# A differential-attention and Conformer block on 8 cores: two score bank sets and four probability buffers in the last head, five weight slots instead of three

**Trace summary.** One profiled execution on the slowest core, in us unless ns is written; L12 is line 12 of the kernel. 1 busy time (PEld: TensorE's weight loads), 2 busy tenths in 40 slices (PEclk: granted clock), 3 DMA queues, 4 the chain that ended last, 5 costly groups with the idle time before them and its releaser, 6 DMA issues. The chain is left out here.

```text
span 523.0 us, 8070 instructions; the slowest of 8 cores (516.1 to 523.0 us)
## 1 busy us (share of the span) xinstructions
PE 466.7 (89%) x3204; PEld 431.6 (83%) x3204; DVE 337.5 (65%) x448; ACT 258.3 (49%) x476; POOL 170.3 (33%) x118
## 2 busy tenths in 40 slices
PE   2396979997899999999999999999986988999993
PEld 2386969886789989989989988989975978999892
DVE  0267437578597786797777788765653343777944
ACT  2655644324544544554444454443444645776642
POOL 1657264015053213252212351311112123865123
PEclk9998879999699999999999999999999997999997
DMA  7987682034345022345122324120129572665501
GB/s 226 323 262 262 206 277 89 1 126 157 120 159 168 37 82 81 122 142 181 41 80 82 122 106 177 41 81 0 41 82 316 225 240 89 233 203 191 175 2 40
DMA packets 21205, 73.09 MB, mean 140 GB/s; under 512 B 2736, under 2 KB 4144, under 8 KB 21040
## 3 DMA queue, kind: packets, MB, share of 16 engines
q1 hardware_dynamic: 21168, 72.58, 40.9%
HBM read 72.05 MB, written 0.52 MB: 139 GB/s over the span
## 5 line engine op out<-in xcount | busy, mean ns | idle before, releaser
L316 PE MATMUL keep_ps<-at_wv_hi,at_h_hi 128*128 128x256 f32 x320 | 92.1, 288 | 1.0 <-ACT at_v L568 1.0
L316 PE MATMUL keep_ps<-at_wv_lo,at_h_hi 128*128 128x256 f32 x320 | 90.8, 284 | 0.0
L316 PE MATMUL keep_ps<-at_wv_hi,at_h_lo 128*128 128x256 f32 x320 | 90.7, 284 | 0.0
L595 ACT ACTIVATE at_prob<-keep_ps,at_peak 79x1280 f32<-79x1280 f32 x32 | 42.4, 1326 | 86.2 <-DVE at_peak L797 46.3
L797 DVE TENSOR_REDUCE at_peak<-keep_ps 79x1 f32<-79x1280 f32 x32 | 47.5, 1486 | 46.2 <-PE keep_ps L346 46.2
L722 POOL TENSOR_SCALAR at_prob<-at_prob,at_weight 79x1280 f32<-79x1280 f32 x16 | 21.4, 1335 | 170.4 <-DVE at_weight L806 170.1
L316 PEld LDWEIGHTS keep_ps<-at_wv_hi,at_h_hi 128*128 128x128 f32 x320 | 61.2, 191 | 1.9 <-ACT at_v L568 1.2
L316 PEld LDWEIGHTS keep_ps<-at_wv_hi,at_h_lo 128*128 128x128 f32 x320 | 62.2, 194 | 0.0
L316 PEld LDWEIGHTS keep_ps<-at_wv_lo,at_h_hi 128*128 128x128 f32 x320 | 61.1, 191 | 0.0
L307 PE MATMUL keep_ps<-at_h_hi,at_wk_hi 128*128 128x512 f32 (+1 forms) x192 | 50.8, 374 | 8.4 <-DVE at_h_lo L785 8.4
L1122 PE MATMUL keep_ps<-cf_h,cf_unit 128*128 128x158 f32 (+1 forms) x384 | 53.0, 298 | 3.9 <-ACT cf_h L1298 3.9
(11 more groups left out here) (187 smaller groups left out, 908.4 us busy)
## 6 DMA issues: line engine op xcount, KB each, us to landing
cf_unit<-in_w_f SPq DMA_DIRECT2D x40, 512.0 KB, 4.6
at_unit<-in_mod_t SPq DMA_DIRECT2D x32, 512.0 KB, 4.5
at_unit<-in_w_f SPq DMA_DIRECT2D x16, 512.0 KB, 3.6
st_xs<-in_x_t SPq DMA_DIRECT2D x8, 640.0 KB, 7.5
at_unit<-in_w_scale SPq DMA_DIRECT2D x8, 512.0 KB, 6.7
at_unit<-in_w_shift SPq DMA_DIRECT2D x8, 512.0 KB, 5.3
at_kv_raw<-in_w_k SPq DMA_DIRECT2D x8, 512.0 KB, 4.5
at_kv_raw<-in_w_v SPq DMA_DIRECT2D x8, 512.0 KB, 4.3
```

Source lines behind the costliest of these rows:

```text
L316: last = nc.tensor.matmul(out, h[:, kt, tok], w[:, kt // 4, cols], start=(kt == 0 and part == 0), stop=(kt == KT - 1 and part == 2))
L595: nc.scalar.activation(prob[0:QROWS, buf, :], ps[0:QROWS, 0:3, :].rearrange("p b n -> p (b n)")[:, 0:LT], ACT.Exp, bias=peak[0:QROWS, s:s ...
```

**Timings so far.**

| what | value |
|---|---|
| median of 3 runs | 527.67 us (523.28 to 533.36) |
| the profiled execution, its own time | 524.81 us |
| its span on the slowest core | 523.0 us |
| TensorE busy | 466.7 us, 89% |
| VectorE, ScalarE, GpSimd busy | 337.5, 258.3, 170.3 us |
| loaded by one core | 73.09 MB |
| one scale, shift, key or value unit; one piece of x | 512 KB; 640 KB |

**Task.**

```python
shift, scale, gate = jnp.split(silu_c @ mod_w[i] + mod_b[i], 3, axis=-1)
h = x * (1 + scale[:, None, :]) + shift[:, None, :]      # the same for ctx with c_ctx
w_q, w_k, w_v, w_z = jnp.split(w_in, [...], axis=1)
q = apply_rope((h @ w_q)...); k = apply_rope((h @ w_k)...); v = h @ w_v; z = h @ w_z
s = jnp.einsum('bhmqd,bhmkd->bhmqk', qb, k_all) * (ATT_DK ** -0.5)   # 8 heads, 2 maps, 1280 keys
p = jax.nn.softmax(s, axis=-1)
a = p[:, :, 0] - lam * p[:, :, 1]
o = jnp.einsum('bhqk,bhkd->bhqd', a, v_all)
y = (rms_norm(o, subln_g) * (1.0 - lambda_init) * jax.nn.silu(z)) @ w_out
x = layer_norm(DEEPNORM_ALPHA * x + gate[:, None, :] * y, ln_g[i], ln_b[i])
...  # then conformer_conv_mixer and a second layer_norm
```

**Change tried.** The last head gets a second set of score banks (3 to 5) for its odd scores and a fourth probability buffer; its z products move one score later and to banks 6 and 7; the copies of them follow. The exponential of the third score no longer waits for the first difference. The ring of weight units grows from three slots to five. In the second layer, where the semaphores of that ring serve ten slots, the first five slots instead of the first seven then have semaphores of their own. The scratch memory that the program sets aside for dynamic DMA becomes smaller, to make room.

```diff
--- before.py
+++ after.py
@@ -59,7 +59,8 @@
 EARLY_Z = 3
 LATE_Z = HEADS - EARLY_Z
 
-LAST_Z = [(3,), (4,), (5,), (6, 7)]
+LAST_Z = [(), (3,), (4,), (5, 6, 7)]
+LAST_COPIES = [(), (3,), (4,), (5, 6, 7)]
 
 KEY_STEPS = [(0, 1), (2, 3), (4, 5, 6), (7,)]
 
@@ -121,7 +122,7 @@
 
 def attention(nc, io, keep, ps, sems):
     UNITS, KV = unit_order(), kv_order()
-    RING = 3
+    RING = 5
     XS = 3
     at_unit = {u: n for n, u in enumerate(UNITS)}
     at_kv = {u: n for n, u in enumerate(KV)}
@@ -166,7 +167,7 @@
         with ExitStack() as early:
             e = Memory(nc, early, "st")
             xs = e.sb("xs", [P, XS, LT])
-        prob = m.sb("prob", [P, 3, LT])
+        prob = m.sb("prob", [P, 4, LT])
         a_t = m.sb("a_t", [P, 2, 3 * WIN])
 
         rope = keep.work.rearrange("p (a n) -> p a n", a=2)
@@ -222,6 +223,17 @@
         def scale_psum(kt):
 
             return ps[:, 2, 2 * kt:2 * kt + 2]
+
+        def score_banks(g, s):
+
+            at = 3 if g == HEADS - 1 and s % 2 == 1 else 0
+            return ps[0:QROWS, at:at + 3, :].rearrange("p b n -> p (b n)")[:, 0:LT]
+
+        def prob_of(g, s):
+            return prob[0:QROWS, s if g == HEADS - 1 else (0, 1, 1, 2)[s], :]
+
+        def late_z_psum(t):
+            return ps[:, 7 - t % 2, 0:WIN]
 
         def v_slot(p, tile):
             return (p * KEYT + tile) % VRING
@@ -338,10 +350,20 @@
                 if g == 0:
 
                     pe.wait_ge(v_copied, 3)
-            if 4 * g + s > 0:
+            last_head = g == HEADS - 1
+            if last_head and s == 1:
+
+                pe.wait_ge(q_copied, HEADS)
+                pe.wait_ge(v_copied, 3 * HEADS - 1)
+                pe.wait_ge(t_copied_act, 2 * g)
+                pe.wait_ge(t_copied_dve, 2 * g)
+            elif last_head and s > 1:
+                pe.wait_ge(exp_done, 4 * g + s - 1)
+            elif 4 * g + s > 0:
 
                 pe.wait_ge(exp_done, 4 * g + s)
-            for bank, at, n in ((0, 0, BANK), (1, BANK, BANK), (2, L, LC)):
+            base = 3 if last_head and s % 2 == 1 else 0
+            for bank, at, n in ((base, 0, BANK), (base + 1, BANK, BANK), (base + 2, L, LC)):
                 for first, q in ((True, q_a), (False, q_b)):
                     last = nc.tensor.matmul(ps[0:QROWS, bank, 0:n], q[:, mp, rows], k_s[:, mp, at:at + n],
                                             start=first, stop=not first)
@@ -392,6 +414,8 @@
                 between()
             if g > 0:
                 pe.wait_ge(normed, g)
+            if g == HEADS - 1:
+                pe.wait_ge(z_done, HEADS - 1)
             product_v(g, 0)
             transposes(g, 2)
 
@@ -509,12 +533,13 @@
                 mean(g - 1)
             for t in LAST_Z[s]:
 
-                if t < EARLY_Z + 2:
-                    pe.wait_ge(q_copied, HEADS)
+                if t == EARLY_Z:
                     pe.wait_ge(v_copied, 3 * HEADS)
+                elif t == EARLY_Z + 1:
+                    pe.wait_ge(normed, g)
                 else:
                     pe.wait_ge(z_done, t - 1)
-                window_product(ps[:, 5 + t % 2, 0:WIN], ("z", t), h_win).then_inc(z_ready, 1)
+                window_product(late_z_psum(t), ("z", t), h_win).then_inc(z_ready, 1)
         attend(g)
 
 
@@ -588,12 +613,10 @@
             if s == 0 and g > 0:
 
                 act.wait_ge(t_ready, 4 * g)
-            if s == 2:
+            if s == 2 and g < HEADS - 1:
 
                 act.wait_ge(diff_done, 2 * g + 1)
-            buf = (0, 1, 1, 2)[s]
-            nc.scalar.activation(prob[0:QROWS, buf, :],
-                                 ps[0:QROWS, 0:3, :].rearrange("p b n -> p (b n)")[:, 0:LT], ACT.Exp,
+            nc.scalar.activation(prob_of(g, s), score_banks(g, s), ACT.Exp,
                                  bias=peak[0:QROWS, s:s + 1],
                                  accum_out=total[0:QROWS, s:s + 1]).then_inc(exp_done, 1)
 
@@ -691,10 +714,10 @@
             exponential(g, s)
             if s == 0:
                 act.wait_ge(k_lo_done, 2 * HEADS)
-            for t in LAST_Z[s]:
+            for t in LAST_COPIES[s]:
                 act.wait_ge(z_ready, t + 1)
                 nc.scalar.activation(z_s[:, (t - EARLY_Z) * WIN:(t - EARLY_Z + 1) * WIN],
-                                     ps[:, 5 + t % 2, 0:WIN], ACT.Copy).then_inc(z_done, 1)
+                                     late_z_psum(t), ACT.Copy).then_inc(z_done, 1)
 
         act.wait_ge(z_done, HEADS)
         nc.scalar.activation(z_s[:, 0:LATE_Z * WIN], z_s[:, 0:LATE_Z * WIN], ACT.Silu).then_inc(late_silu, 1)
@@ -719,7 +742,7 @@
         def scale(g, i):
 
             pool.wait_ge(weighed, 4 * g + 2 * i + 2)
-            nc.gpsimd.tensor_scalar(prob[0:QROWS, 1 + i, :], prob[0:QROWS, 1 + i, :],
+            nc.gpsimd.tensor_scalar(prob_of(g, 2 * i + 1), prob_of(g, 2 * i + 1),
                                     weight[0:QROWS, i:i + 1], 1.0, ALU.mult, ALU.mult).then_inc(scaled, 1)
 
         nc.gpsimd.memset(mean_w[:], 1.0 / DV).then_inc(set_done, 1)
@@ -795,7 +818,7 @@
         def maximum(g, s):
             dve.wait_ge(s_ready, 4 * g + s + 1)
             nc.vector.tensor_reduce(peak[0:QROWS, s:s + 1],
-                                    ps[0:QROWS, 0:3, :].rearrange("p b n -> p (b n)")[:, 0:LT], AX.X, ALU.max,
+                                    score_banks(g, s), AX.X, ALU.max,
                                     negate=True).then_inc(peak_done, 1)
 
         def weigh(g, i):
@@ -809,9 +832,11 @@
         def difference(g, i):
 
             dve.wait_ge(scaled, 2 * g + i + 1)
-            nc.vector.scalar_tensor_tensor(out=prob[0:QROWS, i, :], in0=prob[0:QROWS, i, :],
+            if g == HEADS - 1 and i == 1:
+                dve.wait_ge(diff_done, 2 * g + 1)
+            nc.vector.scalar_tensor_tensor(out=prob[0:QROWS, i, :], in0=prob_of(g, 2 * i),
                                            scalar=inverse[0:QROWS, 2 * i:2 * i + 1],
-                                           in1=prob[0:QROWS, 1 + i, :], op0=ALU.mult,
+                                           in1=prob_of(g, 2 * i + 1), op0=ALU.mult,
                                            op1=ALU.add).then_inc(diff_done, 1)
 
         def key_rope(h):
@@ -1739,7 +1764,7 @@
             "edge": np.broadcast_to(np.stack([inside[:PAD], inside[PAD + OWN:]])[None], (P, 2, PAD)),
         }
         in_maps.append({**shared, **{k: np.ascontiguousarray(v) for k, v in own.items()}})
-    nc = bacc.Bacc("TRN2", target_bir_lowering=False, num_devices=1)
+    nc = bacc.Bacc("TRN2", target_bir_lowering=False, num_devices=1, dynamic_dma_scratch_size=1024)
     io = {k: nc.dram_tensor(f"in_{k}", v.shape, mybir.dt.from_np(v.dtype), kind="ExternalInput").ap()
           for k, v in in_maps[0].items()}
     out = nc.dram_tensor("out", (P, KT, OWN), F32, kind="ExternalOutput").ap()
```

**After the run.** The kernel now needs 1.8% less time.

The changed kernel takes 0.982 of the time of the kernel before (95% interval 0.977 to 0.987): 514.5 to 516.8 us against 523.2 to 527.7 us, about 9.4 us less. In these four executions of the changed kernel all cores ran at a granted TensorE clock near 0.97, but in the other five of nine, two or four cores ran near 0.92, which puts the median of all nine at 527.62 us (530.51 us over all ten of the kernel before).

The account below looks back on a forecast made before the run. Weight slots were taken to bound the front, the score relay the last head, TensorE most of the rest. 527.7 - 8 - 4 = 515.7, lowered to 515 us because the profiled execution was under the median; range 508 to 521.

Parts of the forecast that it names:

- the first stage: First 75 us: with five weight slots instead of three the DMA queue stays near its full rate; 8 us saved.
- the last head: Scores from 379.5 us: two bank sets and four buffers overlap scores with exponentials; first value product about 4 us sooner.
- the bet on more than 2%: Whole kernel: faster by over 2%, chance 0.60; within 2% 0.38, slower 0.02.
- The walk through the order of the last head: Last head, same durations in the new order: second difference ends near 397 us, 6 us sooner.
- The strongest way to the other side: Front held by GpSimd product, ScalarE sum, modulation and split: 2 us or less, last head 4, time 522; within 2%, 0.38.

**Why the prediction had the right direction and mis-sized both of its terms.**

The forecast was 12 us: 8 from the first stage and 4 from the last head. The kernel gained about 9.4 us, ratio 0.982 with an interval from 0.977 to 0.987, so the bet on more than 2% leaned the wrong way. The 514.5 to 516.8 us of the changed kernel lie beside the forecast of 515, but that is luck: the sum was subtracted from 527.7 us, where the executions it is compared with took 523.2 to 527.7, and two errors of opposite sign met in it. The first stage was put too high (8 us forecast, 5.0 measured), and the last head too low (4 us forecast, 8.1 measured), since the clock had no term in it.

**The main cause of the measured outcome is the second set of score banks in the last head; the ring of weight slots comes second.** With the new last head alone the kernel took 0.989 of the time before, with five weight slots alone 0.993. With the whole change but a single set of banks it took 0.995, and the last head was as long as ever (31.07 us from the first scores to the first output product, before 30.96). With the second set but only three probability buffers, on the same chip, it took 0.984, and first scores to first transposes 17.29 us, where the full change has 17.14 and the kernel before 23.25; the first value product came 0.8 us later than with four. The later z products were not tried apart from the second set.

**The term of the first stage was mis-sized: 8 us forecast, 5.0 us on the median core (78.6 to 73.6 us for the first query product, which ends that stage), 3.7 us of the time with the ring alone.** The mechanism, that the ring of weight slots holds the loads back, was right. The last shift unit was issued at 49.67 instead of 58.22 us and GpSimd began on it at 55.42 instead of 63.47 us on the core that was read. But that core was the slowest of eight, and its front was the latest: its first query product moved from 82.1 to 73.2 us, 8.9 us, while the cores together ranged from 74.7 to 82.1 us before. The waits of TensorE for the low half of h show the same: on that core 8.4 us in all, over the eight cores 2.8 to 8.4, median 6.4; in the changed kernel 2.8 to 4.7, median 3.7.

```profile
PE keep_ps L307 <- DVE at_h_lo L785: 8.4, 3, 3.8
```
```profile
PE keep_ps L319 <- DVE at_h_lo L808: 2.8, 3, 2.2
```

Above, before, and below, after, from the waits of that core (us in total, times, longest). This wait is not the whole gain. On the median core TensorE was idle for 3.0 us less up to its first query product (24.7 to 21.7 us), and the same 320 products kept it busy for 2.7 us less (54.6 to 51.9 us), at a granted clock of 0.95 instead of 0.93. What the ring could not shorten is the start: up to TensorE's first key product it took 28.0 us before and 28.5 us after, most of the idle time lies in it, and behind it TensorE had only 6.8 us of idle time on the median core before, 3.8 us after. That the loads behind the start are no longer the limit was shown by giving the pieces of x a fourth slot on top: on one core the last piece was issued 4.3 us sooner, and on the median core the first query product came at 74.2 us, against 74.5 with the five weight slots alone.

**The walk through the order of the last head was right: transposes 6 us sooner, measured 6.1.** The value product was put only 4 us earlier, behind the late z products and ScalarE's table load, Silu and copy. It came 5.2 us earlier relative to the first scores (19.5 us after them, before 24.6), so that chain did take back part of the gain, if less than was reckoned: the last z product ended 16.4 us after the first scores, where the forecast had 17.3. The Trainium skill, in "ScalarE: Activation LUTs", section "What ACT_TABLE_LOAD costs", gives 1,283 ns for the load itself and about as much again for a drain. The trace agrees on the first, 1.28 us, but the Silu begins 0.01 us after the load ends, so no drain is seen here; with it the value product would have come later still.

**The term that was missing from the sum is TensorE's clock: 2.9 us.** In the kernel before, TensorE of the slowest core waited four times in the last head, 0.9 to 2.4 us each: ahead of its second, third and fourth scores, as shown here, and for 2.11 us ahead of the transposes.

```profile
384.65 0.46 PE L346 MATMUL keep_ps<-at_k_s,at_q_a 128*79 128x512 f32 x1 [1.24 <-ACT at_prob L595]
...
389.07 0.46 PE L346 MATMUL keep_ps<-at_k_s,at_q_a 128*79 128x512 f32 x1 [0.88 <-ACT at_prob L595]
...
395.01 0.46 PE L346 MATMUL keep_ps<-at_k_s,at_q_a 128*79 128x512 f32 x1 [2.39 <-ACT at_prob L595]
```

Behind those waits its granted clock fell: it was 0.51 to 0.68 on the eight cores between the first value product and the first output product, and six value products took 1.92 us instead of 1.05, the lower of the levels 1.2 and 2.4 GHz. With 22 extra products, whose results nobody reads, put into those gaps the old last head was 28.0 us long on all eight cores, instead of 30.96 on the median core (31.1 on the same chip, in the kernel that only had the ring enlarged), and the kernel took 0.993 of its time. The Trainium skill, "TensorE: Matmul & The Clock Gate", section "What's actually happening", says that a clock gate follows how busy the array has been and that idle is its lower level. With the gaps filled the trace agrees: the granted clock was 1.00 on all eight cores. The changed last head leaves two gaps, 0.8 and 1.3 us, and five of six cores kept the higher clock. Its gain of 8.1 us is thus 6.1 from the overlap, minus 0.95 for the later start of the value product behind the transposes, plus about 2.9 from the clock. This last part did not come everywhere. On a second chip the same last head with three weight slots took 25.3 us instead of 22.9: the granted clock was 0.51 to 0.81 on all eight cores from the value product on, and on one core it stood at 0.81 already ahead of the first wait, which lies ahead of the transposes. And waits did not always bring the clock down: with a single set of banks TensorE waited four times, up to 3.49 us, and on three of eight cores the granted clock stayed at 1.00. The waits are shown to be needed for the fall in the old last head; when they are enough for it stays open.

**The strongest way to the other side, that the front is held by the chain of engines and the time would be 522 us, did not come.** But its core, that TensorE and the chain would soon bind, is what cut the first term.

What stays open: the time kept 9.4 us where the median core gained 10.9. In the profile before, the slowest core's span was 3.0 us above the median core; in the executions of the changed kernel that are compared it was 3.1 to 5.1 us above it. Why the cores spread further was not tried.

**What to carry to other kernels.**

Before a transfer's earlier landing is put into a sum, read it on every core: the slowest one shows the largest waits (8.9 us gained there, 5.0 us on the median core), and once it is faster another core ends last. Where scores, maximum and exponential hand one set of PSUM banks round, a second set can be worth more than another buffer behind the longest wait: the longest wait here, 4.34 us for the difference, was worth 0.15 us to the transposes and 0.8 us to the value product. Gaps of TensorE can have a second price, the clock of the work behind them (2.9 us here), and filling them with products that nobody needs is a cheap way to measure it.

**What was not expected of the hardware.**

No wait of TensorE in the old last head was longer than 2.4 us, and yet behind them its granted clock fell to the lower level on all eight cores; 22 extra products in those waits kept it at the higher one on all eight. With a single set of banks a wait of 3.49 us left it at 1.00 on three cores. Besides the two levels the granted clock read 0.81, on one core of the second chip over 3.2 us in which TensorE was at work without a wait. The same stage of the same kernel differs between the eight cores by 7.4 us (first query product at 74.7 to 82.1 us) although TensorE runs the same 320 products in it on each.
